# Loads that wait for a place move from the sync queue to ScalarE's, caches come in one load, and a difference moves up on Pool

**Profile.** One profiled execution on the slowest core, in us unless ns is written; L12 is line 12 of the kernel. 1 busy time (PEld: TensorE's weight loads), 2 busy tenths in 40 slices (PEclk: granted clock), 3 DMA queues, 4 the chain that ended last, 5 costly groups with the idle time before them and its releaser, 6 DMA issues.

```text
span 174.6 us, 2865 instructions; the slowest of 8 cores (163.5 to 174.6 us)
## 1 busy us (share of the span) xinstructions
PE 147.3 (84%) x1058; PEld 132.1 (76%) x1058; DVE 101.8 (58%) x221; ACT 89.0 (51%) x224; POOL 72.4 (41%) x71
## 2 busy tenths in 40 slices
PE   7797989957959149939999998199999999999990
PEld 7796879956939029929999997189989998688850
DVE  1546994348990699595667482055936665211293
ACT  3659768669440883394064460665858033520340
POOL 1009573258900369326056400466267815340031
PEclk9999999997896965996999999969999999999999
DMA  5999979920029991089002889998260002900024
GB/s 115 262 214 335 294 245 289 290 119 2 0 86 270 296 338 39 3 219 388 29 0 22 213 242 158 264 315 288 101 206 35 4 0 35 329 4 0 0 120 150
DMA packets 11366, 27.57 MB, mean 158 GB/s; under 512 B 2804, under 2 KB 4792, under 8 KB 11224
## 3 DMA queue, kind: packets, MB, share of 16 engines
q1 hardware_dynamic: 11352, 27.39, 53.1%
HBM read 26.00 MB, written 1.51 MB: 158 GB/s over the span
## 4 chain that ended last, share of the span: by engine, by line
PE 44%; DMA 23%; DVE 11%; SPq 8%; ACT 7%; issue 5%; POOL 1%; POOLq 0%; ACTq 0%; DVEq 0%
PE pa L542 21%; PE pj L542 21%; DMA w_raw<-in_weights 17%; DMA x_g<-in_xt 6%; DVE h_lo L1078 3%; DVE m_lo L1084 2%; ACT w_hi L847 2%; DVE s_sb L1194 2%; ACT prob L908 2%; DVE w_lo L1067 2%; SPq L364 1%; SPq L416 1%; SPq L411 1%; DVE pt L1214 1%; SPq L359 1%
## 5 line engine op out<-in xcount | busy, mean ns | idle before, releaser
L452 POOL TENSOR_TENSOR w_lo<-w_raw,w_hi 128x512 fp32r<-128x512 f32 x32 | 45.0, 1426 | 45.7 <-ACT w_hi L847 45.7
L542 PE MATMUL pj<-h_hi,w_hi 128*128 128x260 f32 (+2 forms) x176 | 55.3, 314 | 2.4 <-DVE h_lo L1078 1.7
L542 PE MATMUL pj<-h_lo,w_hi 128*128 128x260 f32 (+2 forms) x176 | 53.1, 302 | 0.0
L542 PE MATMUL pj<-h_hi,w_lo 128*128 128x260 f32 (+2 forms) x176 | 52.9, 301 | 0.0
L847 ACT ACTIVATE w_hi<-w_raw 128x512 fp32r<-128x512 f32 x65 | 37.1, 621 | 19.9 <-DMA w_raw<-in_weights 19.8
L542 PEld LDWEIGHTS pj<-h_hi,w_hi 128*128 128x128 f32 x176 | 35.9, 204 | 6.0 <-issue 2.7
L1067 DVE TENSOR_TENSOR w_lo<-w_raw,w_hi 128x512 fp32r<-128x512 f32 x34 | 31.1, 949 | 10.9 <-ACT w_hi L847 10.9
L542 PEld LDWEIGHTS pj<-h_lo,w_hi 128*128 128x128 f32 x176 | 35.8, 203 | 0.0
L542 PEld LDWEIGHTS pj<-h_hi,w_lo 128*128 128x128 f32 x176 | 35.6, 202 | 0.0
L542 PE MATMUL pa<-w_hi,y_hi 128*128 128x512 f32 x32 | 12.6, 393 | 0.0
L542 PE MATMUL pa<-w_lo,y_hi 128*128 128x512 f32 x32 | 12.5, 391 | 0.0
(11 more groups left out here) (205 smaller groups left out, 283.2 us busy)
## 6 DMA issues: line engine op xcount, KB each, us to landing
w_raw<-in_weights SPq DMA_DIRECT2D x30, 512.0 KB, 9.5
w_raw<-in_weights SPq DMA_DIRECT2D x6, 256.0 KB, 8.3
bias<-in_bias SPq DMA_DIRECT2D x2, 768.0 KB, 6.7
late_raw<-in_weights SPq DMA_DIRECT2D x3, 512.0 KB, 6.9
x_g<-in_xt SPq DMA_DIRECT2D x3, 388.0 KB, 10.0
m_t<-in_mt SPq DMA_DIRECT2D x1, 1024.0 KB, 12.3
res<-in_x_rows SPq DMA_DIRECT2D x1, 1024.0 KB, 9.3
g_post<-in_post_g SPq DMA_DIRECT2D x1, 512.0 KB, 3.9
```

The source lines that it names most:

```text
L452: pool.tensor_tensor(w_lo[slot][:, part], raw[:, part], w_hi[slot][:, part].bitcast(F32), ALU.subtract).then_inc(pool_split, 1)
L542: return pe.matmul(out, lhsT, rhs, start=start, stop=stop)
```

**Timings so far.**

| | before |
|---|---|
| median of 2 runs | 175.82 us (175.3 to 176.35) |
| profiled execution's own time | 176.37 us |
| span of its slowest core, core 0 | 174.6 us, mean granted clock 0.941 |
| span of its fastest core, core 4 | 163.5 us, mean granted clock 0.952 |
| busy on core 0: PE, DVE, ACT, POOL | 147.3, 101.8, 89.0, 72.4 us |
| moved by DMA | 27.57 MB, 158 GB/s over the span |

**Computes.**

```python
h = rms_norm(x, pre_g)                       # 2048 prompt rows, and 8 x 4 sample rows; D = 1024
cb, cc, ch, cz, q, k, v, sz, mq, mz = split(h @ w_in)
u = cc * ch                                  # (a) short gated convolution, 384 channels
y_conv = cb * conv3(u) * silu(cz)
y_swa = attention(q, k, v, window 128, ALiBi, sinks) * silu(sz)     # (b) 6 heads, 2 kv heads, dim 64
mk, mv = rms_norm(mem, mem_g) @ w_mk, rms_norm(mem, mem_g) @ w_mv   # 256 memory rows
y_mem = attention(mq, mk, mv) * silu(mz)     # (c) 4 heads, dim 64
y = x + rms_norm(concat(y_conv, y_swa, y_mem) @ w_out, post_g)
# the 4 sample rows of a sequence attend to cached k, v (128 rows) and cached mk, mv (256 rows);
# new k, v, mk, mv, and the last two rows of u are outputs as well
```

**Patch.** Both bias loads, the caches and the post-norm operands are issued by ScalarE, in steps of its own program (the first bias in Q0, the second after Z1, the caches after Z3, the post-norm operands in CC0). On the sync queue the tiles 4 to 32 follow one another, with only the small constants, m_t and the convolution's state between them; the stores and the last three tiles come after. The six cache tables become slices of one `cache` tensor, and three of the post-norm operands slices of one `small` tensor, joined on the host. Pool takes k's low part ahead of its split in step Z0, and r_x squared in Z1. The memory rows' conversions move to the steps Z1, Z2, M0 and M1, and Pool's sum of their squares is spread over three steps. `msq` and `m_diag` lie in other places.

```diff
-M_AT = {"Z0": (0, 1), "Z1": (2, 3), "Z2": (4, 5), "M0": (6, 7)}
+M_AT = {"Z1": (0,), "Z2": (1, 2, 3), "M0": (4, 5), "M1": (6, 7)}
+M_ADDS = {"M0": range(1, 4), "M1": range(4, 6), "Z3": range(6, 8)}
...
+        conv_at = here()
         cc_t, u_buf = sb("cc_t", [P, NC_OUT]), sb("u_buf", [P, 3, NU])
-        c_at = here()
         c_t = sb("c_t", [P, NC_OUT])
-        (m_diag,) = shared(nc.sbuf_base, c_at, [("m_diag", [P, NM])])
         cb_t, g_t, cy_t = sb("cb_t", [P, NOUT]), sb("g_t", [P, NOUT]), sb("cy_t", [P, OWN])
+        (msq,) = shared(nc.sbuf_base, conv_at, [("msq", [P, MSQ, NM])])
...
-            for n in range(4, 7):
+            for n in range(4, 8):
                 load_w(n)
-            sp.wait_ge(h_ready, KT)
-            sp.wait_ge(squares, KT)
-            sp.dma_start(bias[:], bias_d[0]).then_inc(bias_loaded, 16)
             for to, of in ((seen, seen_d), (sink, sinks.to_broadcast([P, NH]))):
                 sp.dma_start(to[:], of).then_inc(swa_loaded, 16)
-            load_w(7)
+            for n in range(8, 10):
+                load_w(n)
             sp.dma_start(m_t[:], mt_d).then_inc(mt_loaded, 16)
-            for n in range(8, 11):
-                load_w(n)
-            sp.wait_ge(sw_max, 3)
-            sp.dma_start(bias[:], bias_d[1]).then_inc(bias_loaded, 16)
-            for n in range(11, 14):
+            for n in range(10, 14):
                 load_w(n)
             for to, of in ((st_in, state_d), (cwt, cw_d)):
                 sp.dma_start(to[:], of).then_inc(conv_loaded, 16)
-            for n in range(14, 18):
+            for n in range(14, N_TILES - LATE):
                 load_w(n)
-
-            sp.wait_ge(sw_s, NH * NBLK)
-            for to, of in ((kt_s, kt_d), (v_c, cache_v), (mkt_s, mkt_d), (mv_c, cache_mv), (bias_s, bias_s_d),
-                           (sink_s, sink_s_d)):
-                sp.dma_start(to[:], of).then_inc(cache_loaded, 16)
-            for n in range(18, 22):
-                load_w(n)
-
-            sp.wait_ge(sw_exp, 3 * NBLK)
-            sp.wait_ge(proj_done, AT["MV1"] + 1)
-            for to, of in ((g_post, post_g.to_broadcast([P, D])), (g_post_s, post_gs), (quarters, quarters_d),
-                           (xs_res, xs_q), (res, x_rows.rearrange("(b p) d -> p b d", p=P))):
-                sp.dma_start(to[:], of).then_inc(post_loaded, 16)
-
             sp.dma_start(k_old, ck_old).then_inc(stored, 16)
             sp.dma_start(v_old, cv_old).then_inc(stored, 16)
             sp.wait_ge(evacuated, EVAC["K0"])
             sp.dma_start(k_p, k_sb[:, SAMPLE - W:SAMPLE]).then_inc(stored, 16)
+            sp.dma_start(k_new, k_sb[:, SAMPLE:NT]).then_inc(stored, 16)
             sp.wait_ge(v_ready, 1)
             sp.dma_start(v_p, v_sb[:, NBLK, :, :]).then_inc(stored, 16)
-            sp.dma_start(k_new, k_sb[:, SAMPLE:NT]).then_inc(stored, 16)
             sp.dma_start(v_new, vn_s[:]).then_inc(stored, 16)
             sp.wait_ge(evacuated, EVAC["MK1"])
             sp.dma_start(mk_p, mk_sb[:, :, 0:NM // NCORES]).then_inc(stored, 16)
             sp.wait_ge(mv_ready, 2)
             sp.dma_start(mv_p, mv_sb[0:NM // NCORES, 0, :]).then_inc(stored, 16)
-            for n in range(22, N_TILES):
+            for n in range(N_TILES - LATE, N_TILES):
...
-            def add_squares(made, squares_of, ring, ks, total, added):
-
-                for i, k in enumerate(ks[1:]):
+            def add_squares(made, squares_of, ks, total, added):
+
+                for k in ks:
                     pool.wait_ge(made, k + 1)
-                    if i:
-
-                        pool.wait_ge(added, i)
-                    pool.tensor_tensor(total[:], total[:] if i else squares_of[:, ks[0], :], squares_of[:, k % ring, :],
+                    if k > 1:
+
+                        pool.wait_ge(added, k - 1)
+                    pool.tensor_tensor(total[:], total[:] if k > 1 else squares_of[:, 0, :], squares_of[:, k, :],
                                        ALU.add).then_inc(added, 1)
...
             for n, name in enumerate(IN_TILES):
+                if name == "Z0":
+                    pool.wait_ge(k_hid, 1)
+                    sub(k_lo[:], k_sb[:], k_hi[:]).then_inc(k_lowed, 1)
                 if n + LO_LEAD in POOL_TILES and n + LO_LEAD >= 8:
                     split(n + LO_LEAD)
-                if name == "Z0":
-                    pool.wait_ge(k_hid, 1)
-                    pool.tensor_tensor(k_lo[:], k_sb[:], k_hi[:].bitcast(F32), ALU.subtract).then_inc(k_lowed, 1)
+                if name == "Z1":
                     pool.tensor_tensor(r2_x[:], r_x[:], r_x[:], ALU.mult).then_inc(squared, 1)
-                if name == "M0":
-                    add_squares(m_squares, msq, MSQ, range(KT), msq_sum, m_adds)
+                if name in M_ADDS:
+                    add_squares(m_squares, msq, M_ADDS[name], msq_sum, m_adds)
                 if name == after(M_COLS):
...
+            def load_bias(i):
+
+                if i == 0:
+                    act.wait_ge(h_ready, KT)
+                else:
+                    act.wait_ge(sw_max, 3 * i)
+                act.dma_start(bias[:], bias_d[i]).then_inc(bias_loaded, 16)
+
+            def load_cache():
+
+                act.wait_ge(sw_s, NH * NBLK)
+                act.dma_start(cache[:], cache_d).then_inc(cache_loaded, 16)
+
+            def load_post():
+
+                act.wait_ge(sw_exp, 3 * NBLK)
+                act.wait_ge(proj_done, AT["MV1"] + 1)
+                act.dma_start(g_post[:], post_g.to_broadcast([P, D])).then_inc(post_loaded, 16)
+                act.dma_start(small[:], small_d).then_inc(post_loaded, 16)
+                act.dma_start(res[:], x_rows.rearrange("(b p) d -> p b d", p=P)).then_inc(post_loaded, 16)
...
+                if name == "Q0":
+                    load_bias(0)
+                if name == after(SWA_S[0]):
+                    load_bias(1)
+                if name == after(SWA_S[1]):
+                    load_cache()
+                if name == "CC0":
+                    load_post()
...
```

More of the change, by code:

```diff
@@ L141, in split_of, with layer @@
     return False, VEC_HALVES.index((n, half)) + 1
-def layer(nc, xt_d, mt_d, x_rows, weights, bias_d, seen_d, ident_d, quarters_d, post_g, post_gs, cw_d, state_d,
-          sinks, sink_s_d, bias_s_d, kt_d, cache_v, mkt_d, cache_mv, ck_old, cv_old, xs_q,
+def layer(nc, xt_d, mt_d, x_rows, weights, bias_d, seen_d, ident_d, post_g, small_d, cw_d, state_d, sinks, cache_d,
+          ck_old, cv_old,
           y_prompt, y_sample, conv_p, k_p, v_p, mk_p, mv_p, conv_s, k_old, k_new, v_old, v_new):
@@ L187, in layer @@
         (m_t,) = shared(nc.sbuf_base, m_lo_at, [("m_t", [P, KT, NM])])
-        o_nat, g_post_s, xs_res, o_nat_s, quarters = shared(nc.sbuf_base, m_at, [
-            ("o_nat", [P, NBLK, D]), ("g_post_s", [P, SG]), ("xs_res", [P, SG]),
-            ("o_nat_s", [P, SG]), ("quarters", [P, P])])
+        o_nat, o_nat_s, small = shared(nc.sbuf_base, m_at, [
+            ("o_nat", [P, NBLK, D]), ("o_nat_s", [P, SG]), ("small", [P, 2 * SG + P])])
+        g_post_s, xs_res, quarters = small[:, 0:SG], small[:, SG:2 * SG], small[:, 2 * SG:]
         w_raw = [sb(f"w_raw{s}", [P, D]) for s in range(RAW)]
@@ L193, in layer @@
         w_lo = [sb(f"w_lo{s}", [P, D], F32R) for s in range(WS)]
[L196 to L199, removed]
+        y_hi, y_lo = sb("y_hi", [P, KT, OWN], F32R), sb("y_lo", [P, KT, OWN], F32R)
         y_s = sb("y_s", [P, KT, 32])
@@ L214, in layer @@
         v_sb, vn_s = sb("v_sb", [P, 1 + NBLK, NKV, HD]), sb("vn_s", [ST, P])
+        mk_at = here()
         mk_sb, mv_sb = sb("mk_sb", [P, 2, NM]), sb("mv_sb", [P, 2, NM])
+        (m_diag,) = shared(nc.sbuf_base, mk_at, [("m_diag", [P, NM])])
         seen, ident, ones = sb("seen", [P, 2, W]), sb("ident", [P, P]), sb("ones", [P, P])
@@ L247, in layer @@
         s_at = here()
-        kt_s, v_c = sb("kt_s", [P, W]), sb("v_c", [W, P])
-        mkt_s, mv_c = sb("mkt_s", [P, 2, NM]), sb("mv_c", [P, 2, NM])
-        bias_s, sink_s = sb("bias_s", [32, W + ST]), sb("sink_s", [32, 1])
+        cache = sb("cache", [P, W + P + 4 * NM + W + ST + 1])
+        kt_s, v_c = cache[:, 0:W], cache[:, W:W + P]
+        mkt_s = cache[:, 2 * W:2 * W + 2 * NM].rearrange("p (k t) -> p k t", k=2)
+        mv_c = cache[:, 2 * W + 2 * NM:2 * W + 4 * NM].rearrange("p (k t) -> p k t", k=2)
+        bias_s = cache[0:32, 2 * W + 4 * NM:3 * W + 4 * NM + ST]
+        sink_s = cache[0:32, 3 * W + 4 * NM + ST:3 * W + 4 * NM + ST + 1]
         prob_s, mprob_s = sb("prob_s", [32, W + ST]), sb("mprob_s", [64, NM])
@@ L497, in _ @@
             split(2, [0])
-            add_squares(squares, sq, SQ, range(KT // 2), sq_sum, sq_added)
+            add_squares(squares, sq, range(1, KT // 2), sq_sum, sq_added)
             split(2, [1])
@@ L533, in _ @@
             pool.wait_ge(scaled, 1)
-            pool.wait_ge(post_loaded, 5 * 16)
+            pool.wait_ge(post_loaded, 3 * 16)
```

(48 more changed lines are left out.)

**Outcome.** The kernel now needs 7.7% less time.

The changed kernel takes 163.36 us (median, 11 runs) against 177.21 us for the kernel before (10 runs); the ratio is 0.9235, with a 95% interval of 0.9185 to 0.9285. The profiled execution took 162.27 us; the spans of its cores run from 157.1 to 160.2 us, where they ran from 163.5 to 174.6 us. The medians hold a few disturbed runs, the ratios do not.

A forecast was written before the change was run, and what follows sets the result against it. TensorE was taken as bound by one queue's order, not its work or DMA rate. Gains 4.4 + 5 + 2.5 + 2.3 less 2 make 12.2 us, 175.8 to 163.6; predicted 163.5 us, range 158 to 169.5.

The forecast's parts named there:

- late stall: TensorE's wait for mpt, behind a weight load held by the post-norm loads and stores: counted as gone, 4.4 us.
- middle stall: TensorE's wait for pt, 6.0 us: counted as mostly gone, about 5 us, with that block's softmax chain staying.
- k's low part: TensorE's wait for k_lo: 2.5 of 3.1 us gone, being made ahead of Pool's split, with tile 8 ahead of m_t.
- m_diag wait: TensorE's wait for m_diag, 3.0 us: stays, as it follows from the order on ScalarE.
- The clock: TensorE's granted clock of 0.73 and 0.69 after stalls, costing 2.9 and 1.7 us: half regained, 2.3 us.
- counterweights: Costs against the gain: about 1 us for DMA issues on ScalarE, 1 us for two m_lo pieces on VectorE.
- rival: ScalarE held by its issues and a late first-block bias return each stall elsewhere: 176 us; within 2% was given 0.05.

**Why the prediction was right.**

In what follows, prob is what VectorE makes of the window attention's exponentials, pt is prob transposed and masked, mpt is the same for the memory's attention (copied by ScalarE), k_lo is the low part of k, m_lo that of the memory rows, and m_diag a matrix that ScalarE makes for the memory rows' norm. TensorE reads all of them. The late block is the three post-norm loads and the eight stores that stood ahead of tile 22 on the sync queue. A point is one hundredth of the ratio to the kernel before.

**Main cause.** Weight loads no longer stand in one queue behind loads and stores that wait or take long to issue. ScalarE converts weight tiles in program order with the pieces of attention, so a late tile held back results that TensorE was waiting for. With the moved loads and stores put back into the sync queue at their old places, and everything else of the change kept, the kernel took 173.61 us, a ratio of 0.994 to the kernel before; with only the queues changed in the kernel before, it took 162.57 us, a ratio of 0.931; the whole change has 0.9235.

**Where the time came from.** Core 0 spans 174.6 us before and 159.4 us after. TensorE's busy time there fell from 147.3 to 142.2 us, so its idle time fell from 27.3 to 17.2 us: 10.1 us of idle time and 5.1 us of busy time. The forecast was 163.5 us for a measured 163.36 us, from a gain of 12.2 us on a base of 175.8; against the base measured later, 177.21 us, the medians give 13.85 us. The mechanism was the one that was forecast. That the time came out within 0.2 us is luck: several terms of the sum were off, in opposite directions, and the base moved.

**The late stall (forecast: 4.4 us, gone).** Right: no core of the changed kernel waits for mpt. With the late block alone put back ahead of tile 22 the kernel took 169.39 us (0.972); on its slowest core ScalarE stood still for 8.53 us in front of tile 22, and TensorE waited 5.2 us for mpt. What the forecast did not separate is wait and issue time: with the post-norm loads back but the stores behind the weights, it took 164.24 us (0.937).

**The middle stall (forecast: 5 of 6.0 us).** The mechanism was right, and the size too large: the wait for pt fell from 6.0 to 2.3 us on core 0, so 3.7 us, and the wait for prob beside it rose from 2.5 to 3.3 us, so the two together gave 2.9 us. With the second bias alone put back ahead of tile 11 the kernel took 165.93 us (0.947), and TensorE waited 8.4 us for pt on the slowest core. The pt wait that stays does not come from the queues alone: with only the queues changed in the kernel before, TensorE waited 0.4 us or less for pt on every core, but 3.4 to 4.7 us for prob. The two waits together are 3.4 to 5.1 us there and 3.7 to 5.6 us in the changed kernel, so the rest of the change moved idle time from one wait to the other more than it took any away.

**k's low part (forecast: 2.5 of 3.1 us, from Pool's order and from tile 8's place).** The wait is gone, and either reason is enough for that: with Pool's old order and the queues changed, no core waited for k_lo, and with Pool's new order and the old queue no core waited for it either. But with the old queue seven of the eight cores waited for v_sb, which ScalarE makes behind a late tile as well, for 0.3 to 2.3 us. What Pool's order takes off is thus in part paid elsewhere as long as the tiles are late.

**The m_diag wait (forecast: stays, 3.0 us).** Right: it stayed, at 3.5 us on core 0 and 3.5 to 4.0 us on all cores.

**The clock (forecast: half of the loss, 2.3 us).** Mis-sized. The granted clock of core 0 was 0.69 for the 5.5 us after the late stall and 0.73 for 10.6 us after the middle one, a mixture of the levels 2.4 and 1.2 GHz after TensorE had stood idle. The forecast counted these two stretches, 4.6 us, and half of them. It left out two more of the kernel before, 0.79 from 40 to 56 us and 0.89 from 78 to 94 us; by TensorE's 13.0 and 15.9 us of busy time in them they are 2.7 and 1.8 us by estimate. In the changed kernel core 0 has 1.00 from 74 to 144 us, and 0.79 from 48 to 56 and 0.84 from 63.4 to 74 us still. The busy time fell by 5.1 us with the work of TensorE unchanged (1,058 matmuls in both), so more than twice the 2.3 us that were taken. How much a stall costs in clock, the kernel with the late block put back shows: behind the wait of 5.2 us the same 32 matmuls took 6.62 us at 0.60, where they took 4.11 us at 1.00 in the changed kernel, so 2.5 us, which the changed kernel, without the stall, does not pay. The Trainium skill, page "TensorE: Matmul & The Clock Gate", section "What's actually happening", says that the throttled state is the default and activity releases it; the trace agrees with the direction, 0.69 after the stall and 1.00 in the changed kernel's stretch from 106 to 120 us, where TensorE had not stopped.

**The counterweights (forecast: 1 us for issues on ScalarE, 1 us for m_lo).** The first was not found. On core 4 the second bias's issue at 44.90 us (0.34 us) ran while ScalarE's exponentials went on without a gap, and in CC0's step the three post-norm issues at 85.70 to 87.15 us overlapped with copies and conversions. The price of the second stays open. The two pieces of m_lo ahead of the second block's maxima do stand in core 4's chain with 1.18 us, and the exponentials behind them begin there at 64.63 us, against 61.78 us on the same core with only the queues changed, where the pieces lie at their old place. Over the eight cores, though, they begin 1.0 to 2.9 us later on five and 1.9 to 3.0 us earlier on three, and the five are those whose VectorE stood idle longest for the first bias, 1.4 to 2.7 us. The same part of the change also takes two pieces of m_lo away from ahead of the first block. No run moved m_lo alone.

**The sum.** On core 0 the idle time gave 4.4 us (mpt), 3.1 (k_lo) and 3.7 (pt), and lost 0.8 (prob) and 0.5 (m_diag), which is 9.9 of the 10.1 us; the busy time gave 5.1 us. The forecast had 11.9 us for the waits, 2.3 for the clock and 2 against them: too little for the clock, and too much for pt and for the counterweights.

**The rival (every stall returns elsewhere, because ScalarE's issues hold it and the first block's bias lands late: 176 us).** It had one true step, the late first bias. Issued by ScalarE at 30.98 us on core 4, it took 11.1 us to land among the running weights, and VectorE stood idle for 2.1 us in front of it; on six of the eight cores it was 1.2 to 2.7 us. With every load on the sync queue at a later place no core had this idle time, and the ratio was 0.9208 against 0.9235, which is within the intervals. So the step costs little of the time, and nothing of the gain.

**Whether it is the second queue.** It is not. With every load on the sync queue and only the places of the waiting ones changed (first bias after tile 9, second after tile 16, cache after tile 19, post-norm operands after tile 24) the kernel took 160.66 us, ratio 0.9208. The Trainium skill, page "DMA: Bandwidth & Descriptors", section "Rules for kernel authors", says that spreading DMAs over the issuing engines brings no bandwidth and only saves issue time; the times here agree, 0.9208 on one queue against 0.9235 on two, with intervals that overlap.

**What stays open.** The shares of the two blocks, 4.9 points of the ratio for the late block and 2.3 for the second bias, add up to 7.2 points, where all the moved loads and stores put back cost 7.05. That leaves nothing that is clear of noise for the places of the cache and of the first bias, but neither was tried alone, and the shares rest on ratios from different series, between which the level of the kernel before moved by about 1%.

**What to carry to other kernels.**

Read a load queue as a program of its own: a load with a long wait, and equally a run of slow issues such as small stores, delays every transfer behind it. Put it where its wait is already over, or where the next load could not leave anyway; moving it to another engine's queue does the same job but is not needed for it. Look for the cost not at the late tile but at what its in-order consumer makes next, and at the clock after the idle time.

**What the runs showed of the hardware that was not expected.**

The landing times of single weight tiles made most of the spread between cores. On core 4 of the kernel before, the chain had these two loads, against 8.31 and 7.79 us on core 0:

```profile
46.57 5.27 DMA w_raw<-in_weights
...
95.25 5.83 DMA w_raw<-in_weights
```

An earlier weight load of the chain, at 23 us, took 10.70 us on core 4 and 13.44 us on core 0. The three differences, 2.7, 3.0 and 2.0 us, make 7.7 of the 11.1 us by which the spans differ (163.5 and 174.6 us); the block of loads and stores took 1.0 us longer to issue on core 0, and the rest lies in stretches where TensorE was slower. It is not a trait of the core: in other executions of the kernel before core 0 spanned 162.2 to 174.8 us. With loads far ahead of their use, the spans lie within 3.1 us of each other (157.1 to 160.2 us) instead of 11.1, so between these two executions core 4 gained 3.3 us and core 0 gained 15.2: a metric of the slowest core gains more from such a change than a typical core does.

An issue on the sync queue is not a constant. The loads of the late block took 0.33 to 0.43 us each, both in the kernel before and with the block put back. The stores behind them took 0.40 to 1.18 us with the block put back, and single ones much longer: k_p's took 2.15 us in the kernel before, and v_old's 3.03 us on core 5 of the kernel with all moved loads and stores put back. On that core TensorE then waited 6.0 us for mpt, the longest such wait of any run.
